# A conv, attention and expert-retrieval trunk on one core: 32 of 256 tokens take their experts' rows by index

## The chip, the core and the metric

The kernel runs on one core of a Trainium2 chip. The time is that of one execution on the device, in microseconds; smaller is better.

## The reference

Two post-norm layers work on x, 256 tokens by 1024 channels, all in float32. Layer 0 mixes tokens with a convolution module, layer 1 with latent attention. Behind each mixer stands a PEER channel mixer over 16,384 experts, and this is the part that the change touches:

```python
def peer(x, w_q, sub_keys, u, v):            # u, v: 16384 rows of 1024
    q = (xt @ w_q).reshape(T, 8, 2, 128)
    s = einsum('thpd,pnd->thpn', q, sub_keys)         # 128 scores per half key
    sv, si = top_k(s, 16)
    cand = sv[:, :, 0, :, None] + sv[:, :, 1, None, :]
    cv, ci = top_k(cand.reshape(T, 8, 256), 16)
    experts = i1 * 128 + i2                           # 128 experts per token
    gates = softmax(cv)
    a = gelu(einsum('td,tkd->tk', x, u[experts])) * gates
    return einsum('tk,tkd->td', a, v[experts])
```

So each token uses 128 of the 16,384 rows of u, and the same rows of v.

## The kernel before, in words

The kernel computes the PEER mixer densely. For every block of 128 experts it forms the hidden values of all 256 tokens (the u stage), multiplies them by gates that are zero for experts that a token did not choose, and then multiplies by the v block (the v stage). There are 128 u blocks and 128 v blocks in each layer. All weights stream from HBM through SP's queue in 512 KB blocks.

**Blocks.** SP loads a block into one of RING = 3 slots of `raw`. ACT rounds it (`make_high`, L978), and DVE or POOL subtracts to get the remainder (`make_low`, L483). PE multiplies with both parts, in the one-pass float32r type, so that three products stand for one float32 product. `high` and `low` have three slots each; some blocks go to free parts of the big tile instead (`far_homes`).

**The u stage.** The first EARLY = 35 blocks run one at a time (L594): 24 matmuls per block whose moving side is 256 tokens. Meanwhile DVE selects the experts (`select`), and POOL makes the remainders of blocks 3 to 26. PE takes the choice before block CHOSEN_AT = 33 and transposes it (L918). Then come 46 pairs of merged blocks: eight matmuls whose moving side is the rounded tokens beside their remainders, 512 columns (L553), and eight of 256 columns with the weights' remainder (L556). For each pair ACT copies the cross half out (L1234), DVE adds it (L1543), ACT applies gelu, and DVE multiplies by gates (L1550). DVE also makes both remainders of the pair.

**Gates.** They are spread by matmuls of one-hot rows, eight tokens to a batch, 32 batches. A batch stands behind each of the first eight pairs, then behind two pairs in three. DVE makes the one-hot rows (L1513, L1523), PE multiplies them (L934), ACT copies the part of the later blocks (L1261), and DVE multiplies the earlier blocks (L1536).

**The v stage.** For each block, ACT rounds the hidden values (`a_hi`, L1244), DVE makes their remainder (`a_lo`, L1603), and PE runs 12 matmuls (L662): hidden values stationary, 512 columns of v moving, two halves of tokens, two halves of channels. From block GROW_FROM = 63 on, freed hidden rows hold weight blocks made ahead. The last eight blocks finish the first half of the tokens before the second (`combine_tail`), so that the layer norm of one half runs beside the other's matmuls.

All orders are written out by hand. Each engine's program is a fixed list with waits on semaphores; SP's list holds only loads and the output.

Of the kernel before, what the change touches and what calls it, by code (L numbers as in the profile page):

```python
# [77 lines left out]
TRIG_AT = 56  # L78
WEIGHTS_AT = (94, 100, 106)
# [39 lines left out]
GROW_FROM, GROW_EVERY = 63, 8  # L119
# [20 lines left out]
V_FAR_LATE = 64  # L140
for _layer in range(DEPTH):
    for _i in range(GROW_FROM, NKEYS + (LEAD["mla_in"] if _layer == 0 else 0)):
        _k = (_i - GROW_FROM) % (len(V_FAR) + RING + 1)
        if _k < len(V_FAR):
            far(f"v{_layer}", _i, V_FAR[_k])
        elif _k == len(V_FAR) + RING:
            far(f"v{_layer}", _i, V_FAR_LATE)
# [11 lines left out]
for _c in range(_g):  # L159
    _home = ("far", FAR[_c]) if _c in FAR else _c % RING  # L160
    if _home in _last and (_c not in FAR or _last[_home] >= _c - 2 * (len(V_FAR) + RING + 1)):
        USED_BEFORE[_c] = _last[_home] + 1
# [9 lines left out]
def last_high_u(n):  # L172
# [3 lines left out]
    return n + RING + (2 if n < 26 else 1 if n < 31 else 0)  # L176
# [18 lines left out]
def program(nc, x_rows, x_cols, positions, conv_par, diag, mla_par, ln_par, keys, w_uq, w_uk, w_uv,  # L195
            blocks, out):
    with ExitStack() as ctx:
# [10 lines left out]
        raw = sb("raw", [P, RING, D])  # L208
# [14 lines left out]
        mla_p = sb("mla_p", [P, MLA_COLS])  # L223

# [76 lines left out]
        landed = [sem(f"block_landed_{s}") for s in range(RING)]  # L301
        high_made = sem("high_made")
        low_made = [sem(f"low_made_{s}") for s in range(RING)]
# [86 lines left out]
        att_l = sem("attention_out_low")  # L390
        out_ok = sem("output_stored")
# [43 lines left out]
        end_of = {name: FIRST[name] + BLOCKS[name] for name in FIRST}  # L435
        block = ctx.enter_context(nc.Block())
# [3 lines left out]
        def _(sp):  # L440
            def load(name, c):
                slot = c % RING
# [36 lines left out]
        def make_low(eng, ops, c):  # L479

            slot = c % RING
# [5 lines left out]
        def _(pool):  # L487
# [47 lines left out]
        def _(pe):  # L535
            def wait_low(c):

                pe.wait_ge(low_made[c % RING], c // RING + 1)

            def project_merged(layer, pair):  # L540
# [3 lines left out]
                for c in (c0, c0 + 1):  # L544
# [15 lines left out]
            def project_block(name, c, splits=None, release=False):  # L560
                first = FIRST[name]
                if c > 1:
                    wait_low(c)
                if name[0] == "u":

                    out_ = work[:, bank_of(c - first), 0:T]
# [16 lines left out]
                for k in range(KD):  # L583
# [9 lines left out]
                    for n, (w, m) in enumerate(((w_high, xT_high), (w_high, xT_low), (w_low, xT_high))):  # L593
                        mm = nc.tensor.matmul(out_, w[:, cols], m[:, k, :],  # L594
# [180 lines left out]
            for layer in range(DEPTH):  # L775
# [170 lines left out]
                pe.wait_ge(placed, batches_before(layer + 1))  # L946

# [13 lines left out]
        def _(act):  # L961
# [8 lines left out]
            def make_high(c):  # L970
# [3 lines left out]
                slot = c % RING  # L974
                act.wait_ge(landed[slot], 16 * (c // RING + 1))
# [142 lines left out]
            for layer in range(DEPTH):  # L1118
# [101 lines left out]
                def gelu(n):  # L1220
                    A(big[:, n, :], work[:, bank_of(n), 0:T], ACT.Gelu).then_inc(emptied, 1)

                def gelu_pair(pair):
# [4 lines left out]
                    if here < T:  # L1228
                        A(big[:, n:n + 2, here:T], banks[:, :, here:T], ACT.Gelu)
                    A(banks[:, :, 0:here], banks[:, :, 0:here], ACT.Gelu).then_inc(late_ok, 1)  # L1230

                def copy_cross(pair):

                    A(cross[:], work[:, pair_banks(pair), T:2 * T], ACT.Copy).then_inc(cross_ok, 1)  # L1234
# [8 lines left out]
                def a_hi(c):  # L1243
                    A(xT_high[:, (c - v0) % KD, :], big[:, c - v0, :], ACT.Copy).then_inc(a_high, 1)  # L1244
# [791 lines left out]
```

## Time and profile before

| | |
|---|---|
| time, median of 3 runs | 1806.92 us (1805.59 to 1807.14) |
| span of the profiled execution | 1805.5 us |
| busy share PE, PEld, DVE, ACT, POOL | 99%, 87%, 76%, 52%, 12% |
| chain that ended last | PE 89%, DVE 7% |
| HBM read | 321.01 MB, mean 178 GB/s |

The span is that of the profiled execution on the chip; the runs above were timed as a whole, and their median lies 1.4 us above it. PE is the matrix engine's matmuls and PEld its weight loads, which overlap. Shares are of the span, over stages with different limits.

### The profile page before, as it was taken

How to read it: one execution, taken by the hardware profiler on the slowest of the kernel's cores; microseconds unless marked ns; L12 is line 12 of the kernel's file. 1: busy time of each engine (PE TensorE's matmuls, PEld its weight loads, DVE VectorE, ACT ScalarE, POOL GpSimd, SP SyncE). 2: the span in 40 equal slices, each digit the busy share in tenths (PEclk: the TensorE clock that was granted, in tenths of full speed). 3: DMA queues.
4: the chain of work that ended last, by engine and by line, in shares of the span. 5: the costliest groups of instructions: out<-in, count | busy, mean ns of one | idle time of the engine just before them, and what ended most of it. 6: DMA issues, size and time to landing. Idle time of an engine off the chain costs nothing.

```text
span 1805.5 us, 28004 instructions
## 1 busy us (share of the span) xinstructions
PE 1791.5 (99%) x10622; PEld 1570.1 (87%) x10622; DVE 1366.3 (76%) x2461; ACT 945.6 (52%) x1489; POOL 212.6 (12%) x122
## 2 busy tenths in 40 slices
PE   9999999999999999999999999999999999999998
PEld 9889998888888888888888899988888888888886
DVE  7975999888986665666666669998889866666665
ACT  5565445555555455555535454555555554555552
POOL 6720930000000000000004048000000000000000
PEclk9999999999999999999999999999999999999999
DMA  7544555555556566667733346555555566666772
GB/s 240 184 152 153 186 174 168 165 172 166 169 171 211 192 195 195 199 219 245 241 111 116 111 152 195 170 161 171 165 175 164 175 212 196 193 192 207 220 217 79
DMA packets 89413, 323.89 MB, mean 179 GB/s; under 512 B 10048, under 2 KB 10560, under 8 KB 89024
## 3 DMA queue, kind: packets, MB, share of 16 engines
q1 hardware_dynamic: 85248, 307.42, 53.3%
q10 hardware_dynamic: 4032, 14.68, 2.3%
q8 instruction: 85, 1.39, 0.3%
q14 instruction: 48, 0.39, 0.1%
HBM read 321.01 MB, written 1.05 MB: 178 GB/s over the span
## 4 chain that ended last, share of the span: by engine, by line
PE 89%; DVE 7%; DMA 1%; issue 1%; ACT 1%; POOL 0%; SPq 0%; DVEq 0%; ACTq 0%
PE y L662 40%; PE work L553 19%; PE work L556 10%; PE work L594 9%; PE y L934 3%; DVE y L1691 3%; PE work L612 2%; PE y L640 2%; PE work L615 1%; PE work L802 1%; PE y L907 1%; DMA raw<-conv_in 1%; DMA raw<-v 0%; DVE far_homes L483 0%; DMA raw<-u 0%
## 5 line engine op out<-in xcount | busy, mean ns | idle before, releaser
L483 DVE TENSOR_TENSOR low<-raw,high 128x1024 fp32r<-128x1024 f32 x385 | 470.6, 1224 | 136.8 <-ACT high L978 132.2
L978 ACT ACTIVATE high<-raw 128x1024 fp32r<-128x1024 f32 x431 | 453.5, 1053 | 198.3 <-PE work L556 97.6
L553 PE MATMUL work<-xT,high 128*128 128x512 f32 x1472 | 374.0, 396 | 0.1
L662 PE MATMUL y<-high,xT 128*128 128x512 f32 x1296 | 352.6, 390 | 0.0
L553 PEld LDWEIGHTS work<-xT,high 128*128 128x128 f32 x1472 | 264.1, 189 | 47.6 <-DVE low L483 0.5
L662 PE MATMUL y<-far_homes,xT 128*128 128x512 f32 x1320 | 304.8, 390 | 0.2 <-DVE xT L1603 0.2
L662 PEld LDWEIGHTS y<-far_homes,xT 128*128 128x128 f32 x1320 | 247.1, 188 | 51.7 <-DVE far_homes L483 0.6
L662 PEld LDWEIGHTS y<-high,xT 128*128 128x128 f32 x1296 | 243.0, 188 | 50.2
L1244 ACT ACTIVATE xT<-big 128x256 fp32r<-128x256 f32 x256 | 105.3, 416 | 256.8 <-PE y L662 251.4
L556 PEld LDWEIGHTS work<-xT,low 128*128 128x128 f32 x1472 | 200.8, 190 | 14.6
L556 PE MATMUL work<-xT,low 128*128 128x256 f32 x1472 | 205.0, 282 | 0.0
L662 PE MATMUL y<-low,xT 128*128 128x512 f32 x648 | 200.9, 389 | 0.0
L978 ACT ACTIVATE far_homes<-raw 128x1024 fp32r<-128x1024 f32 x149 | 156.8, 1052 | 78.9 <-DMA raw<-v 32.9
L483 DVE TENSOR_TENSOR far_homes<-raw,far_homes 128x1024 fp32r<-128x1024 f32 x118 | 144.2, 1224 | 61.8 <-ACT far_homes L978 61.6
L1603 DVE TENSOR_TENSOR xT<-big,xT 128x256 fp32r<-128x256 f32 x256 | 107.5, 424 | 97.0 <-ACT xT L1244 96.9
L594 PE MATMUL work<-xT,high 128*128 128x256 f32 x960 | 174.7, 284 | 1.7 <-POOL low L483 0.8
L594 PEld LDWEIGHTS work<-xT,high 128*128 128x128 f32 x960 | 149.8, 192 | 2.9 <-POOL low L483 1.0
L662 PEld LDWEIGHTS y<-low,xT 128*128 128x128 f32 x648 | 121.6, 188 | 25.4
L594 PE MATMUL work<-xT,low 128*128 128x256 f32 x480 | 135.9, 283 | 0.0
L1234 ACT ACTIVATE cross<-work 128x512 f32<-128x512 f32 x92 | 55.0, 598 | 151.3 <-PE work L556 151.3
L483 POOL TENSOR_TENSOR low<-raw,high 128x1024 fp32r<-128x1024 f32 x46 | 112.1, 2447 | 159.8 <-ACT high L978 159.6
L594 PEld LDWEIGHTS work<-xT,low 128*128 128x128 f32 x480 | 92.2, 192 | 0.0
(208 smaller groups left out, 1818.8 us busy)
## 6 DMA issues: line engine op xcount, KB each, us to landing
raw<-u SPq DMA_DIRECT2D x256, 512.0 KB, 3.6
raw<-v SPq DMA_DIRECT2D x256, 512.0 KB, 4.3
raw<-wq SPq DMA_DIRECT2D x32, 512.0 KB, 3.7
raw<-conv_in SPq DMA_DIRECT2D x14, 512.0 KB, 4.4
aux<-ln_par ACTq DMA_DIRECT2D x9, 512.0 KB, 6.5
raw<-conv_out SPq DMA_DIRECT2D x8, 512.0 KB, 4.0
raw<-mla_out SPq DMA_DIRECT2D x8, 512.0 KB, 4.7
big<-diag ACTq DMA_DIRECT2D x6, 512.0 KB, 6.2
```

The lines of the kernel that those rows point to most:

```text
L483: ops.tensor_tensor(low_at(c), raw[:, slot, :], high_at(c).bitcast(F32), ALU.subtract).then_inc(low_made[slot], 1)
L553: nc.tensor.matmul(both, w_high[:, cols], xT[:, k], start=(k == 0), stop=False)
L556: mm = nc.tensor.matmul(both[:, 0, :], w_low[:, cols], xT_high[:, k, :], start=False, stop=(k == KD - 1))
L594: mm = nc.tensor.matmul(out_, w[:, cols], m[:, k, :], start=(k == 0 and n == 0), stop=(k == KD - 1 and n == 2))
L612: nc.tensor.matmul(both, w_high[:, cols], xT[:, k], start=(k == 0), stop=False)
L662: mm = nc.tensor.matmul(y[:, 2 * h + m, :], a[:, a_slot, rows], v[:, m * 512:(m + 1) * 512], start=(start and n == 0), stop=(stop and n == 2))
L934: mm = nc.tensor.matmul(y[:, 2 * q + t // 4, cols], onehots[:, q, 2, token], onehots[:, q, part, token], start=(part == 0), stop=(part == 1))
L978: A(high_at(c), raw[:, slot, :], ACT.Copy).then_inc(high_made, 1)
L1234: A(cross[:], work[:, pair_banks(pair), T:2 * T], ACT.Copy).then_inc(cross_ok, 1)
L1244: A(xT_high[:, (c - v0) % KD, :], big[:, c - v0, :], ACT.Copy).then_inc(a_high, 1)
L1603: V.tensor_tensor(xT_low[:, n % KD, :], big[:, n, :], xT_high[:, n % KD, :].bitcast(F32), ALU.subtract).then_inc(a_low, 1)
L1691: return V.scalar_tensor_tensor(dst, padded[:, k, w:w + T], tap(k, w), total, ALU.mult, ALU.add)
```

## The change

The last 32 tokens leave the dense computation. The u stage runs on DT = 224 tokens, in 28 batches of gates, with 39 early blocks and 44 pairs. For the 32 tokens, DVE works out expert numbers and gates, POOL moves them so that 4 groups of 32 partitions hold 32 of each token's 128 experts, and POOL then fetches rows by index: 32 times 128 rows of u and 32 times 128 rows of v a layer, 512 KB each, into three buffers. During the v stage DVE multiplies each set of u rows by the tokens and sums along the row (`side_dot`), ACT applies gelu once, and DVE adds up the weighted v rows (`side_weighted`). Two matmuls with a selector add the four groups into the last 32 rows of the result. In the v stage the 32 tokens' hidden values are zero.

In the merged stage POOL makes the second remainder of each pair, apart from the last two. `raw` gets four slots. The space kept for POOL's DMA descriptors shrinks to 4096 bytes a partition, and a second copy of u with rows of experts is an input. Starts of other work move with the smaller hidden tile.

```diff
 RING = 3
+RAW = 4
 BANKS = 4
-EARLY = 35
+EARLY = 39
 PAIRS = (NKEYS - 1 - EARLY) // 2
-CHOSEN_AT = 33
-EXP_AT = 24
-PICK_LOWS = (27, 33)
+CHOSEN_AT = 37
+EXP_AT = 28
+PICK_LOWS = (31, 37)
 TALL, WIDE = 4, 4
 CANDS = TALL * TOPK + (TOPK - TALL) * WIDE
 BATCH = 8
-BATCHES = T // BATCH
+SIDE = 32
+DT = T - SIDE
+SIDE_AT = P - SIDE
+SIDE_GROUPS = P // SIDE
+SIDE_ROWS = PH * TOPK // SIDE_GROUPS
+SIDE_BUFS = 3
+SIDE_DOTS_AT = {2 + _d * 7 // 4: _d for _d in range(SIDE_ROWS)}
+SIDE_GELU_AT = 58
+SIDE_SUMS_AT = {60 + _d * 7 // 4: _d for _d in range(SIDE_ROWS)}
+BATCHES = DT // BATCH
 DENSE = 8
-PAIR_OF = [_b if _b < DENSE else DENSE + (_b - DENSE) * 3 // 2 for _b in range(BATCHES)]
+PAIR_OF = [_b if _b < DENSE else DENSE + (_b - DENSE) * 7 // 4 for _b in range(BATCHES)]
...
-TRIG_AT = 56
-WEIGHTS_AT = (94, 100, 106)
+TRIG_AT = 64
+WEIGHTS_AT = (107, 111, 115)
...
-GROW_FROM, GROW_EVERY = 63, 8
+GROW_FROM, GROW_EVERY = 71, 8
...
-V_FAR_LATE = 64
...
+        hid = room(0, NKEYS * DT).rearrange("p (b t) -> p b t", t=DT)
+        side_x = room(112, D)
+        side_sum = side_x
+        side_rows = [room(116 + 4 * n, D) for n in range(SIDE_BUFS)]
+        own_picks = room(127, 2 * P).rearrange("p (s k) -> p s k", s=2)
+        pick_ids = picks[:, 0, :].bitcast(I32)
+        selector = cross[:, 0, 0:P]
...
-                slot = c % RING
+                slot = c % RAW
...
-                    sp.wait_ge(high_made, c - RING + 1)
-                    sp.wait_ge(low_made[c % RING], c // RING)
+                    if c >= RAW:
+                        sp.wait_ge(high_made, c - RAW + 1)
+                        sp.wait_ge(low_made[c % RAW], c // RAW)
...
+                pool.wait_ge(block_used, end_of[f"wq{layer}"])
+                nc.gpsimd.memset(xT[:, :, :, DT:T].bitcast(F32), 0.0).then_inc(side_zero, 1)
                 low_stage(u0 + RING, u0 + PICK_LOWS[0])
+                pool.wait_ge(own_picked, layer + 1)
+                for g in range(SIDE_GROUPS):
+                    at = slice(SIDE * g, SIDE * (g + 1))
+                    nc.gpsimd.dma_start(picks[at], own_picks[SIDE_AT:P, :, SIDE_ROWS * g:SIDE_ROWS * (g + 1)]
+                                        ).then_inc(picks_in, 16)
+                    nc.gpsimd.dma_start(side_x[at], x[SIDE_AT:P, 1, :]).then_inc(side_x_in, 16)
+                for pair in range(PAIRS - 2):
+                    make_low(pool, nc.gpsimd, u0 + EARLY + 2 * pair + 5)
+                pool.wait_ge(picks_in, 16 * SIDE_GROUPS * (layer + 1))
+
+                def gather(n):
+                    before = 2 * SIDE_ROWS * layer + n
+                    if before >= SIDE_BUFS:
+                        pool.wait_ge(side_used, before - SIDE_BUFS + 1)
+                    rows, at = (u_rows, n) if n < SIDE_ROWS else (v_rows, n - SIDE_ROWS)
+                    nc.gpsimd.indirect_dma_start(
+                        out=side_rows[before % SIDE_BUFS], out_offset=None, in_=rows,
+                        in_offset=bass.IndirectOffsetOnAxis(ap=pick_ids[:, at:at + 1], axis=0),
+                        element_offset=layer * NKEYS * NKEYS * D
+                    ).then_inc(side_in[before % SIDE_BUFS], 16)
+                for n in range(2 * SIDE_ROWS):
+                    gather(n)
...
-                    both = work[:, bank, :].rearrange("p (s t) -> p s t", s=2)
+                    both = work[:, bank, 0:2 * DT].rearrange("p (s t) -> p s t", s=2)
                     w_high, w_low = high_at(c), low_at(c)
                     for k in range(KD):
                         cols = slice(k * P, (k + 1) * P)
-                        nc.tensor.matmul(both, w_high[:, cols], xT[:, k], start=(k == 0), stop=False)
+                        nc.tensor.matmul(both, w_high[:, cols], xT[:, k, :, 0:DT], start=(k == 0), stop=False)
                     for k in range(KD):
                         cols = slice(k * P, (k + 1) * P)
-                        mm = nc.tensor.matmul(both[:, 0, :], w_low[:, cols], xT_high[:, k, :],
+                        mm = nc.tensor.matmul(both[:, 0, :], w_low[:, cols], xT_high[:, k, 0:DT],
...
+                tokens = DT if name[0] == "u" else T
...
-                        mm = nc.tensor.matmul(out_, w[:, cols], m[:, k, :],
+                        mm = nc.tensor.matmul(out_, w[:, cols], m[:, k, 0:tokens],
...
+                if norm % 2 == 1:
+                    pe.wait_ge(selector_ok, norm // 2 + 1)
+                    pe.wait_ge(side_used, 2 * SIDE_ROWS * (norm // 2 + 1))
+                    for m in range(2):
+                        nc.tensor.matmul(y[:, 2 + m, :], selector, side_sum[:, m * 512:(m + 1) * 512],
+                                         start=False, stop=False)
...
+                    if c == v0 + SIDE_GELU_AT:
+                        act.wait_ge(side_used, SIDE_ROWS * (2 * layer + 1))
+                        A(side_hid[:], side_hid[:], ACT.Gelu).then_inc(side_gelu, 1)
...
+                dve.wait_ge(chosen_ok, layer + 1)
+                mine = slice(SIDE_AT, P)
+                V.scalar_tensor_tensor(own_picks[mine, 0, :].bitcast(I32), chosen[mine, 0, P:T], float(NKEYS),
+                                       chosen[mine, 1, P:T], ALU.mult, ALU.add)
+                V.tensor_copy(own_picks[mine, 1, :], chosen[mine, 2, P:T]).then_inc(own_picked, 1)
...
-                    if pair + 1 < PAIRS:
+                    if pair == PAIRS - 2:
...
                         make_low(dve, V, u0 + n + 5)
...
+                before = 2 * SIDE_ROWS * layer
+                step(V.memset(selector, 0.0))
+                for g in range(SIDE_GROUPS):
+                    at = slice(SIDE * g, SIDE * (g + 1))
+                    last = V.tensor_copy(selector[at, SIDE_AT:P], ident[at, at])
+                last.then_inc(selector_ok, 1)
+
+                def rows_of(n):
+                    dve.wait_ge(side_in[n % SIDE_BUFS], 16 * (n // SIDE_BUFS + 1))
+                    return side_rows[n % SIDE_BUFS]
+
+                def side_dot(d):
+                    rows = rows_of(before + d)
+                    if d == 0:
+                        dve.wait_ge(side_x_in, 16 * SIDE_GROUPS * (layer + 1))
+                    V.scalar_tensor_tensor(rows, rows, 1.0, side_x, ALU.mult, ALU.mult,
+                                           accum_out=side_hid[:, d:d + 1]).then_inc(side_used, 1)
+
+                def side_weighted(d):
+                    n = before + SIDE_ROWS + d
+                    weight = side_hid[:, d:d + 1]
+                    if d == 0:
+                        dve.wait_ge(side_gelu, layer + 1)
+                        step(V.tensor_tensor(side_hid[:], side_hid[:], picks[:, 1, :], ALU.mult))
+                    rows = rows_of(n)
+                    dve.wait_ge(side_used, n)
+                    if d == 0:
+                        V.tensor_scalar(side_sum, rows, weight, None, ALU.mult).then_inc(side_used, 1)
+                    else:
+                        V.scalar_tensor_tensor(side_sum, rows, weight, side_sum, ALU.mult,
+                                               ALU.add).then_inc(side_used, 1)
                 for c in range(v0, end - TAIL):
+                    if c - v0 in SIDE_DOTS_AT:
+                        side_dot(SIDE_DOTS_AT[c - v0])
+                    if c - v0 in SIDE_SUMS_AT:
+                        side_weighted(SIDE_SUMS_AT[c - v0])
...
-    nc = bacc.Bacc("TRN2", target_bir_lowering=False, num_devices=1)
+    nc = bacc.Bacc("TRN2", target_bir_lowering=False, num_devices=1,
+                   dynamic_dma_scratch_size=4096)
```

The remaining lines replace T by DT and `big` by `hid` where hidden values of the u and v stages are read or written, add semaphores, and move two waits on `a_low` with the tables and weights of layer 1.

## Rows read from the trace of the kernel before

**Rows 1.** The page's busy times and shares of the span.
```profile
PE 1791.5 (99%) x10622; PEld 1570.1 (87%) x10622; DVE 1366.3 (76%) x2461; ACT 945.6 (52%) x1489; POOL 212.6 (12%) x122
```

**Rows 2.** Busy time by stretch: the busiest for DMA, then layer 1's stages.
```profile
core 0: us, PE busy (x) PEld busy (x) DVE busy (x) ACT busy (x) POOL busy (x), PEclk, DMA share, GB/s
60.00:70.00 10.00, 10.00 (x48) 8.77 (x47) 9.89 (x26) 7.49 (x17) 6.01 (x9) 1.00 1.01 383
1060.10:1158.70 98.60, 98.60 (x825) 98.60 (x824) 96.53 (x426) 49.26 (x72) 56.96 (x23) 1.00 0.53 172
1158.70:1446.80 288.10, 288.00 (x1986) 255.55 (x1985) 254.01 (x311) 159.10 (x257) 0.00 (x0) 1.00 0.52 168
1449.70:1798.00 348.30, 348.30 (x1538) 288.13 (x1536) 213.90 (x266) 176.33 (x258) 0.00 (x0) 1.00 0.62 192
```

**Rows 3.** PE in order of time, one merged pair: start, length, line, operands, count.
```profile
1438.43 2.00 PE L553 MATMUL work<-xT,high 128*128 128x512 f32 x8
1440.27 1.12 PE L556 MATMUL work<-xT,low 128*128 128x256 f32 x8
1441.23 2.00 PE L553 MATMUL work<-xT,high 128*128 128x512 f32 x8
...
1444.02 2.00 PE L553 MATMUL work<-xT,high 128*128 128x512 f32 x8
```

**Rows 4.** DVE in order of time, one pair with a batch; waits in brackets.
```profile
306.08 0.69 DVE L1543 TENSOR_TENSOR work<-work,cross 128x512 f32<-128x512 f32 x1
306.85 1.22 DVE L483 TENSOR_TENSOR low<-raw,high 128x1024 fp32r<-128x1024 f32 x1
308.00 0.51 DVE L1536 SCALAR_TENSOR_TENSOR big<-y,big 128x344 f32<-128x344 f32 x1
...
310.28 1.23 DVE L483 TENSOR_TENSOR low<-raw,high 128x1024 fp32r<-128x1024 f32 x1 [0.49 <-ACT high L978]
...
312.63 0.69 DVE L1543 TENSOR_TENSOR work<-work,cross 128x512 f32<-128x512 f32 x1
```

**Rows 5.** PE in order of time, the score products of layer 1.
```profile
1053.04 7.31 PE L907 MATMUL y<-big 128*128 128x128 f32 x64
1060.11 0.48 PE L594 MATMUL work<-xT,high 128*128 128x256 f32 x2
```

**Rows 6.** Groups of instructions by line: count, busy us, mean ns, idle before.
```profile
L739 PE MATMUL y<-big 128*128 128x256 f32 x124 | 27.1, 378 | 0.0
...
L483 POOL TENSOR_TENSOR low<-raw,high 128x1024 fp32r<-128x1024 f32 x46 | 112.1, 2447 | 159.8 <-ACT high L978 159.6
...
L1366 DVE SCALAR_TENSOR_TENSOR x<-x,stats,aux 128x1024 f32<-128x1024 f32 x4 | 5.1, 1276 | 0.0
...
L1536 DVE SCALAR_TENSOR_TENSOR big<-y,big 128x952 f32<-128x952 f32 x2 | 2.3, 1143 | 0.0
...
L978 ACT ACTIVATE far_homes<-raw 128x1024 fp32r<-128x1024 f32 x149 | 156.8, 1052 | 78.9 <-DMA raw<-v 32.9 <-issue 19.6 <-PE work L594 15.5
```

**Rows 7.** POOL and DVE in order of time, where they meet.
```profile
93.39 5.75 POOL L483 TENSOR_TENSOR far_homes<-raw,far_homes 128x1024 fp32r<-128x1024 f32 x2 [1.74 <-ACT far_homes L978]
...
94.77 2.10 DVE L1766 SCALAR_TENSOR_TENSOR x<-x,aux 128x1024 f32<-128x1024 f32 x1
...
239.18 2.50 DVE L1457 TENSOR_SCALAR big<-big 128x256 uint32<-128x256 uint32 x1
241.60 0.28 DVE L1458 TENSOR_SCALAR big<-big 128x256 uint32<-128x256 uint32 x1
```

**Rows 8.** In order of time, the choice's last step and PE's use of it.
```profile
264.96 0.42 DVE L1497 TENSOR_TENSOR aux<-big 128x256 f32<-128x256 f32 x1
...
266.63 0.82 PE L918 MATMUL y<-ident,aux 128*128 128x128 f32 x6
```

**Rows 9.** DMA issues: count, size, median us from issue to landing.
```profile
raw<-v SPq DMA_DIRECT2D x256, 512.0 KB, 4.3
...
x<-x_rows ACTq DMA_DIRECT2D x2, 512.0 KB, 7.8
```

More of the change, by code:

```diff
@@ L160 @@
     _home = ("far", FAR[_c]) if _c in FAR else _c % RING
-    if _home in _last and (_c not in FAR or _last[_home] >= _c - 2 * (len(V_FAR) + RING + 1)):
+    if _home in _last and (_c not in FAR or _last[_home] >= _c - 2 * (len(V_FAR) + RING)):
         USED_BEFORE[_c] = _last[_home] + 1
@@ L175, in last_high_u @@
         return n + RING + min(n // 6, RING)
-    return n + RING + (2 if n < 26 else 1 if n < 31 else 0)
+    return n + RING + (2 if n < 30 else 1 if n < 35 else 0)
 def bank_of(n):
@@ L195, in program @@
 def program(nc, x_rows, x_cols, positions, conv_par, diag, mla_par, ln_par, keys, w_uq, w_uk, w_uv,
-            blocks, out):
+            u_rows, blocks, out):
     with ExitStack() as ctx:
@@ L207, in program @@
         far_homes = nc.alloc_sbuf_tensor_at("far_homes", [P, NKEYS, T], F32R, offset=big_at)
-        raw = sb("raw", [P, RING, D])
+        raw = sb("raw", [P, RAW, D])
         high = sb("high", [P, RING, D], F32R)
@@ L223, in program @@
         mla_p = sb("mla_p", [P, MLA_COLS])
+        picks = sb("picks", [P, 2, SIDE_ROWS])
+        side_hid = sb("side_hid", [P, SIDE_ROWS])
         work = ctx.enter_context(nc.psum_tensor("work", [P, 4, 512], F32))
@@ L298, in program @@
         k_masked = room(108, 2 * T).rearrange("p (q t) -> p q t", q=2)
-        landed = [sem(f"block_landed_{s}") for s in range(RING)]
+        landed = [sem(f"block_landed_{s}") for s in range(RAW)]
         high_made = sem("high_made")
-        low_made = [sem(f"low_made_{s}") for s in range(RING)]
+        low_made = [sem(f"low_made_{s}") for s in range(RAW)]
         block_used = sem("block_used")
@@ L390, in program @@
         att_l = sem("attention_out_low")
+        own_picked = sem("side_choice_copied")
+        picks_in = sem("side_choice_in")
+        side_x_in = sem("side_tokens_in")
+        side_in = [sem(f"side_rows_in_{n}") for n in range(SIDE_BUFS)]
+        side_used = sem("side_rows_used")
+        side_gelu = sem("side_hidden_made")
+        selector_ok = sem("selector_made")
+        side_zero = sem("side_columns_cleared")
         out_ok = sem("output_stored")
@@ L435, in program @@
         end_of = {name: FIRST[name] + BLOCKS[name] for name in FIRST}
+        v_rows = blocks["v"].rearrange("l b p n -> (l b p) n")
         block = ctx.enter_context(nc.Block())
@@ L479, in make_low @@
         def make_low(eng, ops, c):
-            slot = c % RING
+            slot = c % RAW
             eng.wait_ge(high_made, c + 1)
@@ L564, in project_block @@
                 if name[0] == "u":
-                    out_ = work[:, bank_of(c - first), 0:T]
+                    out_ = work[:, bank_of(c - first), 0:DT]
                     if c == first + NKEYS - 1:
@@ L946, in _ @@
                 pe.wait_ge(placed, batches_before(layer + 1))
+                pe.wait_ge(side_zero, layer + 1)
                 v = f"v{layer}"
@@ L973, in make_high @@
                 rounded[0] += 1
-                slot = c % RING
-                act.wait_ge(landed[slot], 16 * (c // RING + 1))
+                slot = c % RAW
+                act.wait_ge(landed[slot], 16 * (c // RAW + 1))
                 if c in USED_BEFORE:
@@ L1220, in gelu @@
                 def gelu(n):
-                    A(big[:, n, :], work[:, bank_of(n), 0:T], ACT.Gelu).then_inc(emptied, 1)
+                    A(hid[:, n, :], work[:, bank_of(n), 0:DT], ACT.Gelu).then_inc(emptied, 1)
                 def gelu_pair(pair):
@@ L1227, in gelu_pair @@
                     act.wait_ge(sum_ok, PAIRS * layer + pair + 1)
-                    if here < T:
-                        A(big[:, n:n + 2, here:T], banks[:, :, here:T], ACT.Gelu)
+                    if here < DT:
+                        A(hid[:, n:n + 2, here:DT], banks[:, :, here:DT], ACT.Gelu)
                     A(banks[:, :, 0:here], banks[:, :, 0:here], ACT.Gelu).then_inc(late_ok, 1)
                 def copy_cross(pair):
-                    A(cross[:], work[:, pair_banks(pair), T:2 * T], ACT.Copy).then_inc(cross_ok, 1)
+                    A(cross[:, :, 0:DT], work[:, pair_banks(pair), DT:2 * DT], ACT.Copy).then_inc(cross_ok, 1)
                 def split_after(c):
@@ L1243, in a_hi @@
                 def a_hi(c):
-                    A(xT_high[:, (c - v0) % KD, :], big[:, c - v0, :], ACT.Copy).then_inc(a_high, 1)
+                    A(xT_high[:, (c - v0) % KD, 0:DT], hid[:, c - v0, :], ACT.Copy).then_inc(a_high, 1)
                 for n in range(EARLY):
@@ L1293, in _ @@
                 split_after(u0 + NKEYS - 1)
-                last = work[:, bank_of(NKEYS - 1), 0:T]
+                last = work[:, bank_of(NKEYS - 1), 0:DT]
                 A(last, last, ACT.Gelu).then_inc(late_ok, 1)
@@ L1541, in add_cross @@
                 dve.wait_ge(cross_ok, PAIRS * layer + pair + 1)
-                sums = work[:, pair_banks(pair), 0:T]
-                V.tensor_tensor(sums, sums, cross[:], ALU.add).then_inc(sum_ok, 1)
+                sums = work[:, pair_banks(pair), 0:DT]
+                V.tensor_tensor(sums, sums, cross[:, :, 0:DT], ALU.add).then_inc(sum_ok, 1)
             def late(layer, pair):
@@ L1549, in late @@
                 dve.wait_ge(placed, batches_before(layer) + here // BATCH)
-                V.tensor_tensor(big[:, n:n + 2, 0:here], work[:, pair_banks(pair), 0:here],
-                                big[:, n:n + 2, 0:here], ALU.mult).then_inc(emptied, 2)
+                V.tensor_tensor(hid[:, n:n + 2, 0:here], work[:, pair_banks(pair), 0:here],
+                                hid[:, n:n + 2, 0:here], ALU.mult).then_inc(emptied, 2)
             def late_last(layer):
```

29 lines of the change are left out of this document (14 added, 15 removed).

## The prediction

> **What bounds the kernel.** I read the page's busy shares first. PE is busy for 99% of the span and the other engines for 76% or less [rows 1]. The table by stage then shows where the change falls. The early u blocks (98.6 us of layer 1), the merged pairs (288.1 us) and the v blocks (348.3 us) all have PE full from end to end, and layer 0 looks the same [rows 2]. So a change pays only through PE's own instructions, as long as the engines that feed PE keep up.
>
> The order of PE's work in time gives the prices [rows 3]. A pair of merged blocks takes 5.59 us (1438.43 to 1444.02), so 2.795 a block. Its eight 512-wide matmuls take 1.84 us, 230 ns each, and its eight 256-wide ones 0.96 us, 120 ns each. With a gate spread behind it, the pair returns every 6.55 us, as DVE's cross adds show (306.08 to 312.63) [rows 4], so a spread costs 0.96. Check: 46 pairs and 32 spreads make 257.1 + 30.7 = 287.8, against 288.1 in the stage table. An early block, 24 matmuls of 256 columns, is then 2.88 us, and 34 of them are 97.9 of that stage's 98.6. From 256 to 512 columns the price rises by 110 ns, 0.43 ns a column.
>
> **The change on PE.** The v blocks keep all their matmuls: their moving side is the weight block, and the 32 tokens are only zeros in the stationary side. All the gain must come from the u blocks, where 256 columns become 224 and 512 become 448.
>
> - The 448-wide matmul lies between two measured widths: 230 − 64 × 0.43 = 202.5 ns.
> - The 224-wide one lies below every one-pass width in this trace. By the slope it takes 120 − 32 × 0.43 = 106 ns. Each matmul has its own weight load, though, and the narrowest f32 instructions with such a load, the 128-wide score products, start 110.5 ns apart (64 from 1053.04 to 1060.11) [rows 5]. That may be a floor. Bounds: 106 below, 120 (no gain) above. I take 110, the price of the nearest narrower row.
>
> Per layer at 110 ns:
> - Early blocks: 35 × 2.88 = 100.8 before; 39 × 24 × 0.110 = 103.0 after: +2.2.
> - A merged block becomes 2.795 − 8 × 0.0275 − 8 × 0.010 = 2.495. Then 88 × 2.495 + 28 × 0.96 = 246.5 replaces 288.1: −41.6.
> - Last block: −0.2.
> - The selector product adds two plain f32 matmuls of 512 columns. The plain f32 row costs 218 ns for each of two instructions at 256 columns [rows 6], so 437 a matmul there and 875 here: +1.7.
>
> The sum is −37.9 a layer, −76 in all. At 106 ns it is −44.3 a layer (−89), at 120 ns −21.4 (−43).
>
> **DVE and POOL in the merged stage.** Here DVE works 254 of 288 us [rows 2], and PE is about to become 11% quicker. In the old batch pair DVE starts its cross add at 306.08 and reaches the next one 6.55 later, with only 0.49 us of waiting [rows 4], so 6.06 of work. The change takes one subtraction (1.15 from start to start) out of each pair but the last two: 4.9 us in a pair that will take 2 × 2.495 + 0.96 = 5.95. Towards the end the gate multiply (0.51 here, up to 1.14 [rows 6]) and the late multiply, which grows with it, raise it to about 5.9, but there only 4 pairs in 7 have a batch. POOL's subtraction is 2.45 us [rows 6] and its input is rounded by ACT in 1.05 us, two blocks (5.0 us) ahead of its use: 1.05 + 2.45 fits. So I cost the hand-over at nothing, and the cover is that second block. If the cover is gone, the next block's weights are late.
>
> The shared remainders have a price that DVE does not show alone. Two POOL subtractions took 5.75 us, not 4.9, beside a DVE instruction with both inputs in SBUF that took 2.10 us where its like takes 1.28 [rows 6, 7]. A small TENSOR_SCALAR took 2.50 us beside another, and 0.28 is normal [rows 7]. The Trainium skill, page SBUF — State Buffer, section Who interferes with whom, calls this an exclusive lock: a DVE instruction with two SBUF inputs and a GpSimd one that reads SBUF fully block each other. The rows agree in that the lost time is real, and my sum would change only if the lock fell where DVE has no idle time; that case is a rival below.
>
> **Early stage.** POOL now makes four more remainders there. Its 2.45 us against a 2.64 us block leaves little, but it keeps pace. The four extra fall beside the select chain, which ends at 265.38, only 1.25 us before PE takes its result at 266.63 [rows 8]. PE gets there after 36 blocks of 2.64 instead of 32 of 2.88, about 3 us later. Four collisions cost between nothing and 4 × 2.45 = 9.8 us, so PE waits 0 to 7 us a layer. I take 2, since the rows show one full block (2.2 us) and the rest of the chain takes one input. Total so far −72.
>
> **v blocks.** DVE works 213.9 of 348.3 us [rows 2]. The added 64 products at 1.28 us (the nearest two-input row of that size [rows 6]) make 82: 85%. One falls in every 1.75 blocks; 348.3 us for 128 blocks is 2.72 each, so they are 4.76 us apart; a product delays a block's remainder by 1.28, and DVE runs three blocks ahead. Nothing, then. Each needs 512 KB fetched by index. The trace has no DMA from POOL's queue. Loads of that size landed in 4.3 us (median, raw blocks) to 7.8 us (x_rows, in the crowded start) [rows 9]. Three buffers allow 3 × 4.76 − 1.28 = 13 us if fetches overlap, so even 7.8 is hidden. The Trainium skill, page DMA: Bandwidth & Descriptors, section Anatomy of one DMA, gives 2.0 us plus bytes/436e3 for this path, an estimated 3.2 us here; by it, too, the sum stays. No run here shows it.
>
> The traffic rises from 192 to about 303 GB/s (524 KB in 2.72 us and in 4.76 us). The busiest 10 us moved 383 at a share of 1.01, yet v shows a share of 0.62 at 192 [rows 2], which would make 0.98 at 303. So it is between 79% and full. The fourth raw slot allows a load 4 × 2.72 = 10.9 us from one use to the next, less 1.05 and 1.22 for the two conversions [rows 4, 6]. I cost it and the slot at nothing; a wait in v would be what takes the cover away.
>
> Everything else (the own picks, eight small DMAs on POOL, the zeroing, the moved tables and weights) stands beside full PE stages, and PE is not waiting for it.
>
> **The sum.** The profile's span is 1805.5 us; the median of the runs, 1806.92, is 1.4 above. 1805.5 − 76 + 4 + 1.4 = 1735.
>
> **Rivals.**
> - Weight loads pace the narrow matmuls at 120 ns: −43 + 4, 1768 us. For it: PEld is busy 98.6 of 98.6 us in the early stage [rows 2]. Against it: 110.5 ns for the scores [rows 5].
> - Slower, by the lock: if POOL's 2.45 us come wholly on top of DVE in every pair, eight dense pairs need 7.3 instead of 5.95 (11 us). Among the other 36, a batch pair averages 5.35 + 2.45 = 7.8 and a plain one (cross add, subtraction, late multiply) 2.2 + 2.45 = 4.6, so seven pairs need 4 × 7.8 + 3 × 4.6 = 45 against 4 × 5.95 + 3 × 4.99 = 38.8 (32 us). That is 43 a layer and a time of 1735 + 86 = 1821. It decides from about 2.1 us of blocking in each pair. Against it: POOL's subtraction starts late in the pair, where DVE has idle time.
> - Slower, by the fetches: if they don't overlap, or the DMA engines are full, the distance between products grows. The gain is gone from 4.76 + 36/64 = 5.3 us; at 7.8 us it costs 64 × 3.0 = 195 a layer and 2125 us in all. Against it: three buffers, and 383 GB/s shown [rows 2].
> - Slower, by width: no row shows that one-pass matmuls keep their rate under 256 columns. If they fall to the plain f32 price, 437 × 224/256 = 382 ns, the 1664 narrow matmuls of a layer cost 0.272 us more each: 1735 + 905 = 2640.
> - It does less than it says: PE waits in v for scattered stalls (angle work and products in one iteration), 0.3 to 0.5 us a product, and 64 × 2 of them leave 1780 to 1800.
>
> **Chances.** Forecast (1716 to 1750) 0.58; 120 ns 0.10; scattered stalls 0.10; lock 0.05; fetches 0.10; width 0.07. The range goes from 1716 (106 ns, no waits, 1718) to 1790, which takes in the second case and half of the third; it leaves out about 0.25. A difference under 0.2% (3.6 us) can't be told from none here. Faster: the first three and a little of the fetches, 0.79; same 0.03; slower 0.18.
>
> **What would show it.** Right: u blocks of 2.64 us early and 2.5 merged, a 224-wide spacing near 110 ns, v blocks still 2.72, POOL at some 2.5 us a remainder, DVE near 85% in v without waits for DMA that PE feels. Wrong: a 224-wide spacing of 120 or far above; PE idle in v released by DVE, behind side_rows landing; or PE idle at the start of merged blocks, released by POOL.

## The result, and the profile after

The changed kernel took 1783.24 us (median of 4 runs: 1773.85, 1773.94, 1792.53, 1793.38) against 1806.93; the ratio is 0.9868, 95% interval 0.9839 to 0.9898. I had forecast 1735. So the change gains a third of what I expected, and its runs fall at two values some 19 us apart, which the kernel before did not do (1805.59 to 1807.14). Ratios, here and below, leave out runs that lie over 1.5% above a kernel's fastest, so where a kernel has three values the highest is not in them.

The profiled execution took 1792.53 us. The page's busy times, which answer to [rows 1]:

```profile
PE 1737.4 (97%) x10566; PEld 1548.9 (86%) x10566; DVE 1499.0 (84%) x2537; ACT 913.5 (51%) x1481; POOL 604.2 (34%) x360
```

PE's work fell by 54 us, and PE now has 53 us outside it where it had 14. The same by stretch, in the order early u, merged, v of layer 0, then of layer 1; the last three answer to [rows 2]:

```profile
core 0: us, PE busy (x) PEld busy (x) DVE busy (x) ACT busy (x) POOL busy (x), PEclk, DMA share, GB/s
174.99:278.29 103.30, 103.10 (x922) 102.84 (x921) 101.73 (x428) 53.56 (x80) 70.34 (x35) 1.00 0.57 182
278.29:541.58 263.29, 256.31 (x1881) 241.95 (x1880) 241.05 (x248) 145.49 (x248) 112.24 (x45) 0.99 0.57 182
541.58:902.41 360.83, 353.44 (x1551) 291.80 (x1550) 291.10 (x393) 181.74 (x271) 72.91 (x61) 0.99 0.84 294
...
1048.70:1170.15 121.45, 105.52 (x922) 104.91 (x921) 119.89 (x428) 53.35 (x80) 68.16 (x35) 0.93 0.48 155
1170.15:1433.20 263.05, 255.33 (x1881) 240.82 (x1880) 241.89 (x248) 145.14 (x248) 110.87 (x45) 1.00 0.57 182
1433.20:1783.32 350.12, 350.12 (x1542) 288.88 (x1540) 279.19 (x368) 172.09 (x259) 69.78 (x61) 1.00 0.83 285
```

Three kinds of stretch are longer than forecast. The merged stage fell by 27 us a layer, not 42. Layer 1's early stage rose by 22.7 and layer 0's by 4.5; the forecast was 4.2 for both. Layer 0's v stage rose by 11, layer 1's by 1.8; the forecast was 1.7. PE's list of waits (total us, times, longest) names what ended each:

```profile
PE work L647 <- DVE low L511: 15.7, 3, 15.3
PE work L605 <- DVE big L1613: 10.2, 13, 1.8
PE work L758 <- DVE x L1433: 8.0, 2, 7.4
PE work L605 <- POOL low L511: 3.2, 6, 0.5
```

**PE's own prices came out.** PE in order of time, a merged pair with no wait in it; it answers to [rows 3]:

```profile
419.13 1.88 PE L605 MATMUL work<-xT,high 128*128 128x448 f32 x8
...
421.72 1.80 PE L605 MATMUL work<-xT,high 128*128 128x448 f32 x8
423.36 1.04 PE L608 MATMUL work<-xT,low 128*128 128x224 f32 x8
424.25 1.07 PE L993 MATMUL y<-aux 128*128 128x128 f16 x16
425.13 1.88 PE L605 MATMUL work<-xT,high 128*128 128x448 f32 x8
```

Eight 448-wide ones in 1.64 us (421.72 to 423.36) are 205 ns each, eight 224-wide ones in 0.89 are 111, and the pair takes 6.00 us (forecast 202.5, 110 and 5.95). So most of the loss lies in PE's waits. There are three places.

**A: the early stage of layer 1.** POOL and then DVE in order of time; the count at the end of a row says how many instructions were put together:

```profile
1063.59 2.40 POOL L511 TENSOR_TENSOR low<-raw,high 128x1024 fp32r<-128x1024 f32 x1 [0.27 <-ACT high L1038]
1066.19 7.12 POOL L511 TENSOR_TENSOR far_homes<-raw,far_homes 128x1024 fp32r<-128x1024 f32 x3 [0.20 <-ACT far_homes L1038]
...
1115.74 2.39 POOL L511 TENSOR_TENSOR low<-raw,high 128x1024 fp32r<-128x1024 f32 x1
```
```profile
1087.22 32.86 DVE L1504 TENSOR_TENSOR big<-big 128x1024 f32<-128x1024 f32 x2
1120.01 0.41 DVE L1508 CAST big<-big 128x512 f16<-128x512 uint32 x1
...
1143.36 1.22 DVE L511 TENSOR_TENSOR low<-raw,high 128x1024 fp32r<-128x1024 f32 x1
```

From 1066.19 POOL makes 22 remainders without a pause. The first candidate sum of the choice (L1504, two inputs in SBUF) is recorded from 1087.22 on for 32.0 of these 32.9 us, and ends about a microsecond after POOL's last one. Counted from the start of the stage, the sum ends 29 us later than in layer 0 (70.5 us against 41.7). DVE's own first remainder (block 31) starts at 1143.36, 94.7 us into the stage against 76.5 in layer 0, and PE waits 15.3 us for it. In layer 0 the same sum took 3.15 us and no such wait followed. What came late there was a copy (238.08, L1516, 8.25 us, when it took 0.17 in layer 1), and PE did not wait for it.

**B: the merged stage.** DVE in a pair of the crowded beginning, which answers to [rows 4], and POOL beside it:

```profile
319.57 0.62 DVE L1606 TENSOR_TENSOR work<-work,cross 128x448 f32<-128x448 f32 x1
...
321.88 1.21 DVE L1576 TENSOR_TENSOR aux<-iota,index 128x2048 f16<-128x2048 f16 x1
323.12 3.36 DVE L1586 TENSOR_TENSOR aux<-aux,gate 128x1024 f16<-128x1024 f16 x2
326.40 0.62 DVE L1606 TENSOR_TENSOR work<-work,cross 128x448 f32<-128x448 f32 x1
```
```profile
321.87 3.46 POOL L511 TENSOR_TENSOR low<-raw,high 128x1024 fp32r<-128x1024 f32 x1 [3.38 <-ACT high L1038]
```

DVE has no idle time in these 6.83 us (319.57 to 326.40; its remainder, the gate and the late multiply stand in the lines left out). POOL's remainder starts with the one-hot comparison (L1576), is held up by it (3.46 us, not 2.4), and then holds up the scaling: the two take 3.36 us, the first of them 2.76 where its like takes 0.69.

**C: the end of layer 0's v stage.** ACT, DVE and PE:

```profile
887.03 1.06 ACT L1038 ACTIVATE far_homes<-raw 128x1024 fp32r<-128x1024 f32 x1 [13.60 <-PE y L715]
```
```profile
888.12 1.22 DVE L511 TENSOR_TENSOR far_homes<-raw,far_homes 128x1024 fp32r<-128x1024 f32 x1 [13.44 <-ACT far_homes L1038]
889.27 1.21 DVE L1422 SCALAR_TENSOR_TENSOR x<-x,y 128x1024 f32<-128x1024 f32 x1
```
```profile
884.73 2.88 PE L715 MATMUL y<-far_homes,xT 128*128 128x512 f32 x12
895.00 1.97 PE L758 MATMUL work<-ident,x 128*128 128x128 f32 x8 [7.38 <-DVE x L1433]
```

ACT rounds the fourth block of the late projection ahead of the layer norm. Its home is now that of the 121st v block (11 blocks back; before, 12 back, the 120th). The last eight v blocks are read once for each half of the tokens, so the 120th is free before the norm and the 121st only in the second pass. DVE's remainder waits for ACT 13.4 us, and the norm of the first half is queued behind it on DVE.

### The profile page after: what moved, and what is told of

Same layout as the page of the kernel before. It is cut to its first block and busy times, and to the rows that moved or that the text cites. A ratio compares the mean times of both kernels' runs of the same rounds, so it can differ in the third digit from the quotient of the medians.

```text
span 1790.7 us, 28192 instructions
## 1 busy us (share of the span) xinstructions
PE 1737.4 (97%) x10566; PEld 1548.9 (86%) x10566; DVE 1499.0 (84%) x2537; ACT 913.5 (51%) x1481; POOL 604.2 (34%) x360
## 5 line engine op out<-in xcount | busy, mean ns | idle before, releaser
L511 DVE TENSOR_TENSOR low<-raw,high 128x1024 fp32r<-128x1024 f32 x310 | 400.6, 1296 | 70.4 <-ACT high L1038 67.0
L511 POOL TENSOR_TENSOR low<-raw,high 128x1024 fp32r<-128x1024 f32 x132 | 331.7, 2518 | 338.9 <-ACT high L1038 338.9
L605 PE MATMUL work<-xT,high 128*128 128x448 f32 x1408 | 324.5, 373 | 14.7 <-DVE big L1613 10.2
L715 PE MATMUL y<-far_homes,xT 128*128 128x512 f32 x1128 | 263.2, 391 | 0.0
L1304 ACT ACTIVATE xT<-big 128x224 fp32r<-128x224 f32 x256 | 99.0, 391 | 300.3 <-PE y L715 294.5
L647 PE MATMUL work<-xT,high 128*128 128x224 f32 (+1 forms) x1056 | 184.3, 279 | 18.9 <-DVE low L511 15.7
L608 PEld LDWEIGHTS work<-xT,low 128*128 128x128 f32 x1408 | 184.4, 191 | 5.6
L608 PE MATMUL work<-xT,low 128*128 128x224 f32 x1408 | 184.2, 273 | 0.0
L568 POOL DMA_INDIRECT big<-v,picks x64 | 80.5, 1258 | 237.5 <-DVE big L1711 196.5
L647 PE MATMUL work<-xT,low 128*128 128x224 f32 (+1 forms) x528 | 146.7, 278 | 0.0
L1671 DVE TENSOR_TENSOR xT<-big,xT 128x224 fp32r<-128x224 f32 x256 | 98.1, 387 | 43.4 <-ACT xT L1304 43.1
```

Of the source, the lines that this page charges most:

```text
L511: ops.tensor_tensor(low_at(c), raw[:, slot, :], high_at(c).bitcast(F32), ALU.subtract).then_inc(low_made[slot], 1)
L568: nc.gpsimd.indirect_dma_start(out=side_rows[before % SIDE_BUFS], out_offset=None, in_=rows, in_offset=bass.IndirectOffsetOnAxis(ap=pick_i ...
L605: nc.tensor.matmul(both, w_high[:, cols], xT[:, k, :, 0:DT], start=(k == 0), stop=False)
L647: mm = nc.tensor.matmul(out_, w[:, cols], m[:, k, 0:tokens], start=(k == 0 and n == 0), stop=(k == KD - 1 and n == 2))
L715: mm = nc.tensor.matmul(y[:, 2 * h + m, :], a[:, a_slot, rows], v[:, m * 512:(m + 1) * 512], start=(start and n == 0), stop=(stop and n == 2))
L1304: A(xT_high[:, (c - v0) % KD, 0:DT], hid[:, c - v0, :], ACT.Copy).then_inc(a_high, 1)
```

## The experiments

The line numbers differ a little from kernel to kernel. Ratios are to the kernel before, with their 95% interval.

**again: the changed kernel, unedited.**

> The changed kernel once more, unedited. Its four runs so far fell at two values, about 1774 and 1793 us, and the profiled one (1792.5) holds a PE gap of 15.6 us in the early u blocks of layer 1. If that gap is what makes the difference, more runs show the same two values and a profile near 1774 has no such gap. If the two values have another cause, the gap of 15.6 us stands in a profile of either value.

Six runs: 1773.59, 1773.66, 1790.31, 1792.16, 1808.91 and 1810.49; the ratio is 0.9882 (0.9846 to 0.9917). The profiled one took 1773.59 us. The sum's line (least, median, longest ns) in this kernel, then in the one profiled first:

```profile
L1504 DVE TENSOR_TENSOR big<-big x4: 1329/2239/3155, 213.8 to 1088.0; 128x1024 f32<-128x1024 f32 x2, 128x768 f32<-128x768 f32 x2
```
```profile
L1504 DVE TENSOR_TENSOR big<-big x4: 946/2236/31995, 213.5 to 1119.1; 128x1024 f32<-128x1024 f32 x2, 128x768 f32<-128x768 f32 x2
```

At 1773.59 there is no long sum, PE has no 15 us wait, and both early stages take 102.80 us. The gap makes the difference. There is a third value, another 18 us up, which I had not expected. It fits both layers held up, which the profile of lows_back below shows; no profile of the changed kernel itself at this value was kept.

**early_pause: POOL pauses twice in the early stage.**

```diff
-                low_stage(u0 + RING, u0 + PICK_LOWS[0])
+                low_stage(u0 + RING, u0 + 18)
+                pool.wait_ge(cands_ok, 2 * (layer + 1))   # DVE, behind each candidate sum
+                low_stage(u0 + 18, u0 + 28)
+                pool.wait_ge(ranks_ok, layer + 1)         # DVE, behind the ranks
+                low_stage(u0 + 28, u0 + PICK_LOWS[0])
```

> POOL waits twice in the early remainders: before block 18 until DVE has made the candidate sums, before block 28 until DVE has made the ranks. Theory (DVE's instructions with SBUF inputs can't run while POOL's remainders follow each other without a pause): the candidate sum that took 32.0 us takes under 3 us in both layers, the 15.6 us gap goes, both early stages take 101 to 103 us (now 103.3 and 121.5), and all runs fall at one value, 1768 to 1774 us. Rival (the select chain is simply too long for 36 narrower blocks, whatever POOL does): the sum gets shorter but PE still waits 10 us or more for the chain or for the paused remainders, and the time stays at 1774 to 1793.

1772.52 us (1771.89 to 1773.72, 5 runs), 0.9811 (0.9798 to 0.9824). POOL's pause and the sum's line:

```profile
1088.06 7.23 POOL L514 TENSOR_TENSOR low<-raw,high 128x1024 fp32r<-128x1024 f32 x3 [2.03 <-DVE big L1511]
```
```profile
L1511 DVE TENSOR_TENSOR big<-big x4: 945/1144/1356, 213.2 to 1087.0; 128x1024 f32<-128x1024 f32 x2, 128x768 f32<-128x768 f32 x2
```

Both early stages take 102.72 us and all runs fall at one value. With a pause of 2.03 us in POOL's run the wait of 32 is gone, so the chain's own length is not what PE waits for. The rival falls. The sums stand beside the first of the two pauses; what the second adds was not run by itself.

**flat: no growing lead.** ACT's lead makes POOL's run unbroken: with one block more after every sixth, three times over, POOL is asked for seven remainders in six blocks, 7/6 x 2.36 = 2.75 us a block, and a block takes 2.69.

```diff
-        return n + RING + min(n // 6, RING)
+        return n + RING
```

> The changed kernel with one edit: in the early blocks ACT no longer rounds a block further ahead after every sixth block, so POOL gets one remainder a block (2.4 us of 2.69) where it got seven in six blocks (2.8 of 2.69). Theory (what starves DVE is that POOL's remainders follow each other without a pause, because the growing lead asks more of POOL than it can do in the stage): POOL pauses about 0.2 us before each remainder, the candidate sum takes under 5 us, and the runs fall at one value, 1772 to 1778. Rival (POOL's share of the time, not the missing pause, is the cause): the sum still takes 15 us or more in one or both layers and the runs stay at three values, 1773, 1791 and 1809.

1779.46 us (1778.51 to 1781.11, 5 runs), 0.9848 (0.9834 to 0.9861). POOL's rows around the sum:

```profile
1087.05 2.39 POOL L511 TENSOR_TENSOR far_homes<-raw,far_homes 128x1024 fp32r<-128x1024 f32 x1 [0.29 <-ACT far_homes L1038]
1089.73 3.08 POOL L511 TENSOR_TENSOR far_homes<-raw,far_homes 128x1024 fp32r<-128x1024 f32 x1 [0.29 <-ACT far_homes L1038]
```

With 0.28 us between remainders the longest sum is 3.16 us in the two layers, at nearly the same POOL work (70.7 us in layer 1's early stage, 71.6 in early_pause). By their times none of the 10 layers of these five runs is held up, and none in early_pause's five, against 8 of 20 in the ten runs of the changed kernel. So the missing pause is the cause, not POOL's share of the time. It is a little slower than expected: near the end of the stage PE waits 0.40 to 0.47 us before each of four blocks for DVE's remainders, those blocks come 3.3 to 3.4 us apart instead of 2.7, and the stage takes 106.1.

**norm_first: the fourth block of the late projection behind the norm of the first half.** ACT's `highs_to` ahead of the norm and DVE's `low_stage` stop one block earlier; DVE makes that remainder after `split_xT(n, 0)`.

```diff
-                    highs_to(FIRST["mla_in"] + 3)
+                    highs_to(FIRST["mla_in"] + 2)
...
-                    low_stage(done, FIRST["mla_in"] + 4)
+                    low_stage(done, FIRST["mla_in"] + 3)
```

> Only the place of one block changes: the fourth block of the late projection, whose room is that of the 121st v block, is rounded and its remainder made after the first half's layer norm instead of ahead of it. Theory (the norm of the first half is queued behind a block that waits for the last pass over the v blocks): the PE gap at the end of layer 0's v stage falls from 7.8 us to under 1.5, and each of the two values falls by 6 to 8 us, to about 1767 and 1786. Rival (the selector product or the side sums make the first half late): the gap stays near 7.8 us and so does the time.

Ten runs: six from 1781.35 to 1783.13 and four from 1799.01 to 1801.23; 0.991 (0.9878 to 0.9941). The DVE row of the norm and the PE rows behind it:

```profile
878.93 1.22 DVE L1422 SCALAR_TENSOR_TENSOR x<-x,y 128x1024 f32<-128x1024 f32 x1 [4.68 <-PE y L715]
```
```profile
884.50 2.89 PE L715 MATMUL y<-far_homes,xT 128*128 128x512 f32 x12
887.23 1.03 PE L758 MATMUL work<-ident,x 128*128 128x128 f32 x8
```

PE goes from the last v matmul to the transposes without a gap, and layer 0's v stage takes 351.01 us instead of 360.83. The profiled run (1782.42) has the early gap in layer 1 alone, and is 10.1 below the profiled run of the changed kernel, which has the same. The times I gave are missed all the same: in all ten runs the times fit one or two layers held up, so the value for none, about 1764, was not seen. The changed kernel had 8 layers held up in 10 runs by the same reading, this one 14 in 10; why more often stays open.

**lows_back: all merged remainders on DVE again.**

```diff
-                for pair in range(PAIRS - 2):
-                    make_low(pool, nc.gpsimd, u0 + EARLY + 2 * pair + 5)
...
-                    if pair == PAIRS - 2:
+                    if pair < PAIRS - 1:
                         make_low(dve, V, u0 + n + 5)
```

> The merged stage's remainders all go back to DVE, none to POOL. Theory (POOL's remainder stretches DVE's two-input instructions by more than it saves): the one-hot scalings take 0.69 us again instead of 2.76, a pair with a batch takes about 6.0 us throughout (now 6.8 to 7.5 in pairs 6 to 10), the merged stage falls from 263 to 252 to 256 us a layer, and the time by 14 to 20 us, to 1756 or 1776. Rival (DVE has too much to do, and sharing helps): DVE's 1.15 us more a pair make pairs with a batch 6.5 to 7 us, the merged stage is 268 to 275 us, and the time 1784 to 1817.

Runs at 1750.73, 1752.00, 1768.91, 1769.38, 1786.99 and 1787.51; 0.9743 (0.9705 to 0.978). Each value is some 22 us below one of the changed kernel's. The profiled run is the slowest; its early and merged stages by stretch, and PE's longest wait:

```profile
174.22:295.61 121.39, 105.47 (x922) 104.87 (x921) 119.83 (x428) 53.36 (x80) 68.44 (x35) 0.93 0.47 156
...
1054.71:1176.10 121.39, 105.47 (x922) 104.87 (x921) 119.83 (x428) 53.45 (x80) 68.11 (x35) 0.93 0.47 155
1176.10:1428.18 252.08, 251.65 (x1881) 239.55 (x1880) 230.64 (x290) 148.27 (x248) 4.12 (x3) 1.00 0.59 195
```
```profile
PE work L645 <- DVE low L511: 30.9, 4, 15.2
```

The merged stage falls to 252.1 us, at the full clock; combined, below, shows the same 252.0. DVE does 42 more subtractions in it and is busy for 10 us less than when POOL helped. The sharing itself was the loss. Both early stages are held up here (121.39 us each), which fits the third value.

**pool_beside: the combined kernel below, with work on POOL that nobody waits for.** In every merged pair but the last two POOL subtracts two halves of `x` into a free room, when the block that it had in the changed kernel has been rounded.

```diff
+                for pair in range(PAIRS - 2):
+                    pool.wait_ge(high_made, u0 + EARLY + 2 * pair + 6)
...
+                    nc.gpsimd.tensor_tensor(side_rows[0], x[:, 0, :], x[:, 1, :],
+                                            ALU.subtract).then_inc(beside, 1)
```

> The combined kernel, with one subtraction of 1024 columns (two inputs in SBUF, its result used by nobody) on POOL in every pair but the last two, at the time at which POOL's remainder stood in the changed kernel. PE and DVE wait for none of them. Theory (the loss in the merged stage is DVE's two-input instructions being held up): the one-hot scalings take 2.7 us again, pairs with a batch 7 to 8 us, and the merged stage 275 to 300 us instead of 252, the time 1787 to 1837. Rival (PE waited for POOL's late remainder itself, as its wait list says in places): nothing waits for POOL now, the stage stays at 252 and the time at 1741.

1833.03 us (1832.27 to 1833.82, 4 runs), 1.0142 (1.0126 to 1.0157); the merged stages take 297.9 and 298.6. POOL and the DVE row that it meets:

```profile
319.14 3.42 POOL L571 TENSOR_TENSOR big<-x 128x1024 f32<-128x1024 f32 x1 [4.52 <-ACT high L1051]
```
```profile
320.35 3.29 DVE L515 TENSOR_TENSOR low<-raw,high 128x1024 fp32r<-128x1024 f32 x1
```

The pair costs 7.9 us (319.14 to 327.08, POOL's next start). It is the remainder that is held up here (3.29 us, 1.21 alone), not the scaling that I named; the loss per meeting, 2.08 us, is the same. No data passes between POOL and the others, so the loss is the meeting itself and not a late remainder.

**combined: the pauses, the norm and the remainders.** The three edits above in one kernel.

> The three edits together: POOL's two pauses, the fourth block of the late projection after the norm, all merged remainders on DVE. If the three waits are separate places on PE's path, their gains add: 1772.5 (paused) - 2 x 11 (merged stage 263 to 252) - 9.5 (end of the first v stage) = 1741 us, at one value, and PE's stages are 103, 252, 350 us a layer. If one of them covers another, the time is 1748 or above.

1740.53 us (1739.68 to 1741.10, 5 runs), 0.9632 (0.9618 to 0.9645): faster than both kernels. PE is busy for 1723.0 of 1738.4 us, and the stages take 102.7, 252.0 and 350 to 351 us. The three gains add.

**combined_raw3: the same with RAW = 3.**

> As the combined kernel, with three raw slots instead of four. The prediction costed the fourth slot at nothing: then 1741 us, within 2, and the v blocks still 2.72 us. Rival (with 300 GB/s of loads and fetches a load takes so long that the fourth slot is needed): ACT waits for raw blocks in the v stages, PE behind it, and 0.1 to 0.5 us a v block make 1765 to 1870 us.

1789.39 us (1786.31 to 1791.13, 4 runs), 0.9896 (0.9881 to 0.9911). ACT's waits in layer 0's v stage (total us, times, longest) with three slots:

```profile
ACT high L1043 <- DMA raw<-v: 58.9, 39, 4.6
ACT far_homes L1043 <- DMA raw<-v: 51.9, 34, 4.1
```

With four slots the same two waits make 3.9 us (2.9 and 1.0). With three, the v stages take 377.8 and 363.8 us instead of 351.0 and 350.1, and the early stages lose 4.4 to 4.8 each. The fourth slot is worth 49 us at this traffic.

## Why the prediction was wrong

| stretch, layer 0 / layer 1, us | before | forecast | profiled after | combined |
|---|---|---|---|---|
| early u | 98.8 / 98.8 | 103.0 / 103.0 | 103.3 / 121.5 | 102.7 / 102.7 |
| merged u and the last block | 290.7 / 290.8 | 248.9 / 249.0 | 263.3 / 263.1 | 252.0 / 252.0 |
| v | 349.8 / 348.4 | 351.5 / 350.1 | 360.8 / 350.1 | 351.0 / 350.1 |

**PE's sum held in the main.** With the waits taken away the change is worth 66 us (1806.95 to 1740.53). PE's sum said 76, or 72 with the 4 us of waiting that I took. The difference is a merged block of 2.53 us (421.72 to 424.25), or 2.59 behind a gate spread (419.13 to 421.72), instead of 2.5, and a 224-wide price of 111 to 112 ns instead of 110. That layer 0's early stage came out at 103.3 for a forecast of 103.0 is partly luck: the forecast was 101.0 of work and 2 of waiting, the runs show 102.7 and 0.6. The rivals of 120 ns and of the plain f32 price are out. The v blocks lose nothing to fetches and products: layer 1's v stage rose by 1.8, as the selector product's 1.7 would, with the DMA share at 0.83.

**"So I cost the hand-over at nothing" failed.** It cost 11.2 us a layer (263.2 less 252.0). I compared 4.9 us of DVE work with a pair of 5.95 and checked that POOL's chain fits, as if the two ran side by side. The pair is 6.83 because POOL's remainder takes 2.07 from DVE to save it 1.15: 4.9 + 2.07 = 7.0, near enough. I had this mechanism as a rival, and set it aside since "POOL's subtraction starts late in the pair, where DVE has idle time". In the crowded pairs DVE has none. The rival's own 43 us a layer were too many. From the first of DVE's cross adds to the eleventh the changed kernel takes 68.5 us in either layer, lows_back 59.9 and 59.4: these ten steps hold 8.6 and 9.1 of the 11.2, near the 11 worked out for the crowded pairs. All the other pairs lose 2 to 3 us, so most of the 32 went into DVE's slack. The lock that the prediction takes from the Trainium skill, page SBUF — State Buffer, section Who interferes with whom, agrees with pool_beside (2.08 us lost per meeting).

**"PE waits 0 to 7 us a layer. I take 2" failed in layer 1.** That stage took 18.7 us more than without the wait (121.45 less 102.72). I counted four collisions, one remainder each. I wrote that POOL "keeps pace", and did not see that at 2.69 us a block it no longer catches up with the growing lead, so that one collision can last for the rest of its run. My reason for taking only 2, that "the rest of the chain takes one input", was a misreading: the candidate sums take two, and in the kernel before the shorter ones already took 3.16 us each beside POOL, when they take 0.95 without it (early_pause). From DVE's groups by line of the kernel before (count, busy us, mean ns, idle before):

```profile
L1441 DVE TENSOR_TENSOR big<-big 128x768 f32<-128x768 f32 x2 | 6.3, 3160 | 0.0
```

The section of the Trainium skill's page SBUF — State Buffer named above says, of DVE's 2-port modes, that whoever issues first gets the shared ports "for the whole instruction". The sum, an instruction with two SBUF inputs, lost not one such turn but 13 of POOL's instructions in a row.

**"Everything else ... stands beside full PE stages, and PE is not waiting for it" failed at the end of layer 0's v stage**: 9.8 us (360.83 less 351.01). The far homes went from a cycle of 12 blocks to one of 11, and I did not follow which block each home waits for and what is queued behind it.

These sum to 22.3 (merged, both layers) + 18.7 (early, layer 1) + 0.6 (early, layer 0: 103.30 less 102.72) + 9.8 = 51.4 us of the 57.5 between the forecast and the profiled 1792.5. PE's prices, less the 4 us of waiting that the forecast held, make most of the rest (1740.5 less 1735). The fourth slot, costed at nothing with the kernel as it stands, does what the prediction called its cover: taken away, it costs 49 us.

What decides whether a sum gets in after one remainder (3.2 us) or waits for the end of POOL's run (32) in the same kernel stays open. The recorded start does not tell: in the profiles of the changed kernel, norm_first and lows_back the sum starts 0.18 to 0.20 us ahead of POOL's next remainder where it got in, and 0.18 to 0.25 where it had to wait. The runs show only that a pause of 0.28 us in POOL's run is enough.

## What to carry to other kernels

Before work goes from DVE to POOL (GpSimd), add up what each POOL instruction takes from DVE's two-input instructions beside it: here 2.07 us to save 1.15. Where a side engine has to keep pace, check its rate against the new, faster pace with every catch-up in it, since a run without a pause held up the other engine here for 32 us; a pause of 2.03 us at the right place, or of 0.28 between the instructions, ended that. When a ring of homes gets shorter, follow each home to the last use before it, and look at what is queued behind the wait on both engines.

## What the hardware showed that was not expected

DVE's instruction with two SBUF inputs was held for 32 us by a chain of 2.36 us instructions on POOL, and a plain copy of 16 columns, with one input, for 8.25 us instead of 0.17. Both came free as POOL's run ended: the sum at 1119.2, 1.1 us after POOL's last remainder, the copy at 246.33 when that remainder ended at 246.30.

Both long waits cost PE more than their length. After the one of 15.3 us in layer 1 (1129.33 to 1144.64) the granted clock was 0.60 over the next 5.4 us, that is for the most part the lower level of 1.2 GHz. After the 7.4 us at the end of layer 0's v stage it was 0.54 from 896.6 to 900.0. The stretch behind the longer one, columns as above:

```profile
1144.60:1150.00 5.40, 5.36 (x30) 5.37 (x31) 5.40 (x3) 0.38 (x1) 0.00 (x0) 0.60 0.47 141
```

PE in order of time, the 224-wide matmuls before and after it:

```profile
1128.50 0.39 PE L647 MATMUL work<-xT,high 128*128 128x224 f32 x2
...
1128.84 0.39 PE L647 MATMUL work<-xT,high 128*128 128x224 f32 x2
...
1145.42 0.63 PE L647 MATMUL work<-xT,high 128*128 128x224 f32 x2
...
1146.06 0.63 PE L647 MATMUL work<-xT,high 128*128 128x224 f32 x2
```

Three take 0.34 us before (1128.50 to 1128.84) and 0.64 after (1145.42 to 1146.06). That is part of why the held-up stage is 18.7 us longer and not 15.3.
